# Recurrent heads with the sigmoid one pair ahead, gate matmuls two pairs ahead, outputs two by two, and a bf16 output projection gated behind the product

## The chip, the cores and the metric

The kernel runs on all 8 cores of one Trainium2 chip. Each core computes one batch element by itself; the cores exchange nothing. The metric is the device time in microseconds of the slowest core. TensorE is called PE here, VectorE DVE, ScalarE ACT, GpSimd POOL, and SyncE, which issues DMAs, SP.

## What is computed

Two trunk layers over 2048 latent tokens of width 1024, with a context of 256 tokens ahead of them. The even layer has four differential attention heads and four bidirectional HGRN2 heads (the recurrent heads here); the odd layer has gMLP and short-convolution groups. The parts that matter, from the reference:

```python
def hgrn_gates(f_raw, lb):
    f = lb + (1.0 - lb) * jax.nn.sigmoid(f_raw.astype(jnp.float32))
    return 1.0 - f, jnp.log(f)
...
        G = jnp.cumsum(gb, axis=2)
        A = jnp.einsum('bhtk,bhsk,bhtsk->bhts', qb, kb, decay)
        o = jnp.einsum('bhts,bhsv->bhtv', A, vb) + jnp.einsum('bhtk,bhkv->bhtv', qb * jnp.exp(G), S)
        S_new = jnp.exp(G_last[:, :, 0, :])[..., None] * S + jnp.einsum('bhsk,bhsv->bhkv', kb * jnp.exp(G_last - G), vb)
...
    y = jnp.concatenate([attn_out(o_al) * jax.nn.silu(pl[3]), hgrn_out(o_bl) * jax.nn.silu(pl[8])], axis=-1)
    x_new = x + gate * jnp.matmul(y, w_out)
```

`gate` is one number per output column, so it may be put on the columns of `w_out` before the product or on the product. The second layer does `x + gate * odd_mix(...)` on the result.

## The kernel before

Each engine has its own instruction stream, written out by hand, with semaphores between them; the order in each stream is that of the code. The stages on a core: adaLN and the input projection (to about 200 us), attention (to about 490 us), the gates of the recurrent heads, the recurrent heads (506 to 867 us), the tail (16 tiles of 128 tokens: first output projection, second layer's norm and projection, gMLP; to 1047 us), and the convolution with the second output projection.

**Recurrent heads.** Four heads, each of five pairs (`N_PAIRS` = 20). A pair is one block of the forward and one of the backward direction (d = 0 and 1), 512 tokens each, but 256 in pair 0 of a head, which is the context. `HGRN_STEP` lists per engine the names of the operations of one step s, and `step_events` says which pair a name belongs to. What the names do, for pair a:

- `f` on PE: the gate projection, 8 matmuls into bank d for each direction (L798). On ACT: Exp from that bank (L892).
- `ln` on ACT: Ln (L939), and in the kernel before also the Exp behind it (L943); together they make the sigmoid. `lf`: the log of f (L951).
- `scan` on DVE: the cumulated logs (L1077). `M` on ACT: small Exps of the chunk middles (L961, L965). `sub` on POOL: middles taken off (L1111). `E` on ACT: decays, two Exps for d = 0 and 1 into `Em` (L903) and two into PSUM (L907).
- `kg` on POOL: sigmoid times `Em` (L1119), for both directions. `qg` on DVE: q times the decay in PSUM (L1055).
- `T`: `kg` transposed by PE into bank 1 (L815) and copied by ACT (L929). `A`: kg with qg on PE (L826), masked by DVE (L1022).
- `U0`, `U1`: the two groups of four chunks of a pair. PE makes the updates (L846), DVE chains the states (L1042), POOL writes `Smid` (L1137).
- `O` on PE: an output block (L859, L865), squared by ACT (L990). `X` and `Y`: in steps with outputs the sum of squares by PE into bank 0 (L884) with Ln and Exp on ACT (L996, L998), else a q block (L806, copied at L977). `fin`: norm on DVE (L1082), gate on POOL (L1125).
- `ada`: a piece of the second adaLN on PE into bank 1 (L873) and its copy by ACT (L981), one per step in 16 steps; POOL then loads weights for a later one (L116). `v`: value projections (L777, 18 of them in the first steps).

A bank is written again only when its reader is done: PE waits on the semaphore `free<bank>`.

**First output projection.** `sp_joint` loads `even_w_out` as f32 in eight pieces through three staging buffers (L1179, L1190); DVE multiplies each by the gate and writes bf16 (`wo`, L1086), in the steps behind the last pair. `pe_tail` then makes 16 matmuls per tile (L1237); DVE adds x to each half of the product (L1336), ACT squares the row (L1298), POOL makes the reciprocal root (L1381, L1383), DVE scales (L1354), POOL shifts (L1387). `c_vn` of the tile two before, which PE needs (L1255), is the last thing on DVE in the loop (L1368), behind POOL's L1394.

## Time and profile before

| | us |
|---|---|
| median of 3 runs | 1226.88 (1225.52 to 1227.17) |
| the profiled execution, its own time | 1219.78 |
| its span on the slowest core (core 6) | 1218.6 |
| PE busy in the span | 1016.6 (83%) |
| ACT / DVE / POOL busy | 664.6 / 617.5 / 465.2 |

Busy shares are means over stages with different limits; the stages named above have to be read by windows. The granted clock of TensorE is a share of full speed (1.00 is 2.4 GHz, 0.50 is 1.2 GHz). In a timeline row the numbers are the start, the duration of the group of instructions, engine and line; in square brackets stands how long the engine had been idle before it and whom it waited for.

### The profile page before, as it was taken

Reading aid. Unit: us, or ns where it says so; the run is one execution under the profiler, and the core shown is the slowest. Engines: PE = TensorE matmul, PEld = TensorE weight load, DVE = VectorE, ACT = ScalarE, POOL = GpSimd, SP = SyncE. Lnnn points to the kernel's source line nnn. Section 1 sums busy time; section 2 is a strip of 40 time slices with the busy share of each in tenths; the row PEclk is TensorE's granted clock in tenths of the full one; section 3 lists DMA queues with packets and bytes.
Section 4 is the critical chain, followed back from the end, with each engine's and each line's share of the span. In section 5 each row is a group of like instructions: output and inputs, shape, how many; then the busy total and the mean of one; then the engine's idle time right before and its main releaser. Section 6 shows DMA issues by size and latency. Waiting matters only on the chain.

```text
span 1218.6 us, 21657 instructions; the slowest of 8 cores (1209.4 to 1218.6 us)
## 1 busy us (share of the span) xinstructions
PE 1016.6 (83%) x7453; PEld 530.2 (44%) x7453; DVE 617.5 (51%) x1379; ACT 664.6 (55%) x967; POOL 465.2 (38%) x475
## 2 busy tenths in 40 slices
PE   1589998999999999998766667643599997899998
PEld 0245454556555655443433333322244443344443
DVE  3359885334433344136646556563456665255343
ACT  1156666999999997444566656651244443222200
POOL 2269994111111111113646547462355553122100
PEclk9799999999999999998878879776799998899999
DMA  9961210700010000200521514109733334320167
GB/s 204 164 144 52 70 35 2 122 2 2 2 16 1 2 1 2 34 1 1 77 37 19 79 18 53 19 18 233 213 108 104 104 105 121 70 69 19 70 208 275
DMA packets 44796, 87.63 MB, mean 72 GB/s; under 512 B 4848, under 2 KB 29584, under 8 KB 43536
## 3 DMA queue, kind: packets, MB, share of 16 engines
q0 software_dynamic: 26544, 29.36, 16.7%
q1 hardware_dynamic: 18144, 56.89, 14.5%
q8 instruction: 60, 0.98, 0.3%
q14 instruction: 48, 0.39, 0.1%
HBM read 98.81 MB, written 16.79 MB: 95 GB/s over the span
## 4 chain that ended last, share of the span: by engine, by line
PE 68%; DVE 9%; issue 7%; DMA 6%; ACT 6%; POOL 4%; another core or an unknown queue 0%; DVEq 0%; ACTq 0%; POOLq 0%; SPq 0%
PE psum L464 13%; PE psum L1429 9%; PE psum L428 7%; PE psum L1264 7%; PE psum L798 6%; PE psum L1438 5%; DMA arena<-ada_w 3%; PE psum L777 3%; DMA arena<-even_w_out 2%; PE psum L787 2%; PE psum L272 2%; PE psum L275 2%; PE psum L286 2%; PE psum L280 2%; DVE arena L1368 2%
## 5 line engine op out<-in xcount | busy, mean ns | idle before, releaser
L479 ACT ACTIVATE arena<-psum 128x1024 bf16<-128x1024 f32 x288 | 265.9, 1103 | 7.9 <-PE psum L464 7.9
L464 PE MATMUL psum<-arena 128*128 128x129 bf16 x2304 | 183.0, 221 | 8.2 <-DVE arena L499 6.0
L464 PEld LDWEIGHTS psum<-arena 128*128 128x128 bf16 x2304 | 130.8, 98 | 76.5 <-issue 61.5
L428 PE MATMUL psum<-arena 64*128 64x512 bf16 x576 | 112.1, 386 | 2.8 <-ACT arena L479 1.6
L1429 PE MATMUL psum<-arena 128*128 128x512 bf16 x512 | 112.8, 384 | 0.0
L1042 DVE SCALAR_TENSOR_TENSOR arena<-arena,psum 128x128 f32<-128x128 f32 x272 | 73.2, 340 | 54.9 <-PE psum L846 54.6
L552 POOL TENSOR_TENSOR arena<-arena 128x4 f32<-128x4 f32 x16 | 16.1, 1009 | 216.8 <-DVE arena L521 216.8
L798 PE MATMUL psum<-arena 128*128 128x512 bf16 (+1 forms) x320 | 87.0, 439 | 6.1 <-ACT arena L977 4.3
L1137 POOL TENSOR_TENSOR arena<-arena 128x512 bf16<-128x512 f32 x64 | 66.4, 1058 | 58.9 <-DVE arena L1042 58.9
L1264 PE MATMUL psum<-arena 128*128 128x512 bf16 x384 | 87.8, 386 | 0.0
L1429 PEld LDWEIGHTS psum<-arena 128*128 128x128 bf16 x512 | 50.7, 99 | 61.7 <-issue 2.7
L1111 POOL TENSOR_TENSOR arena<-arena 128x256 f32<-128x256 f32 (+3 forms) x40 | 22.5, 583 | 136.8 <-ACT arena L961 136.8
L1237 PE MATMUL psum<-arena 128*128 128x512 bf16 x256 | 60.9, 394 | 8.5 <-POOL arena L1125 8.5
L846 PE MATMUL psum<-arena 64*128 64x128 bf16 x288 | 17.1, 248 | 53.6 <-ACT arena L929 46.3
L1524 POOL TENSOR_TENSOR arena<-arena 128x512 bf16<-128x512 f32 x16 | 26.1, 1629 | 92.7 <-DVE arena L1496 92.7
L798 PEld LDWEIGHTS psum<-arena 128*128 128x128 bf16 x320 | 35.3, 115 | 50.9 <-issue 34.3
L377 POOL TENSOR_TENSOR arena<-arena 128x1024 bf16<-128x1024 f32 x18 | 42.4, 2355 | 37.8 <-DVE arena L327 37.7
L1264 PEld LDWEIGHTS psum<-arena 128*128 128x128 bf16 x384 | 37.5, 99 | 43.3 <-issue 3.0
L389 POOL TENSOR_TENSOR arena<-arena 128x16 f32<-128x16 f32 (+1 forms) x18 | 50.0, 2777 | 14.6 <-DVE arena L344 14.6
L1438 PE MATMUL psum<-arena 128*128 128x512 bf16 x256 | 55.4, 379 | 0.0
L499 DVE COPY arena<-psum 128x390 f32<-128x390 f32 (+1 forms) x48 | 21.9, 512 | 62.8 <-PE psum L464 62.8
L1298 ACT ACTIVATE arena<-arena 128x1024 bf16<-128x1024 f32 x16 | 16.9, 1057 | 66.7 <-DVE arena L1336 66.7
(182 smaller groups left out, 1869.3 us busy)
## 6 DMA issues: line engine op xcount, KB each, us to landing
arena<-x SPq DMA_DIRECT2D x32, 512.0 KB, 4.9
out<-arena SPq DMA_DIRECT2D x32, 512.0 KB, 4.8
arena<-ada_w POOLq DMA_DIRECT2D x16, 512.0 KB, 6.9
arena<-out SPq DMA_DIRECT2D x16, 512.0 KB, 5.7
arena<-ada_w POOLq DMA_DIRECT2D x4, 1024.0 KB, 31.1
arena<-even_w_A POOLq DMA_DIRECT2D x4, 1024.0 KB, 57.3
arena<-even_w_out SPq DMA_DIRECT2D x8, 512.0 KB, 14.6
arena<-odd_w_D POOLq DMA_DIRECT2D x4, 1024.0 KB, 11.3
```

Of the source, the lines that this page charges most:

```text
L377: pool.tensor_tensor(out=k.xb[t % 2], in0=k.xt[t % 3], in1=k.bc[r][:, 0:D], op=ALU.add).then_inc(s["xb"], 1)
L389: pool.tensor_tensor(out=k.qrs[t % 2][:, lo:16], in0=k.qss[t % 2][:, lo:16], in1=k.mh[:, lo:16], op=ALU.pow).then_inc(s["qrs"], 1)
L428: mm = pe.matmul(k.bank(3 + 2 * (g % 2) + m), lhsT=k.qkT[rows, 4 + b // 4, j * 128:(j + 1) * 128], rhs=k.qkT[rows, b // 4, q0:q0 + 512], s ...
L464: mm = pe.matmul(acc_of(k, m, t)[:, 0:129], lhsT=k.Et[g % 3][:, m * 512 + t * 128:m * 512 + (t + 1) * 128], rhs=k.vaug[:, j, b // 4, 0:129 ...
L479: e = act.activation(out=k.Et[g % 3], in_=k.psum[:, 3 + 2 * (g % 2):5 + 2 * (g % 2), :].rearrange("p b n -> p (b n)"), func=AF.Exp)
L798: mm = pe.matmul(k.bank(u.bank)[:, 0:nt], lhsT=k.wB[h % 2][:, 1 + d, c, :], rhs=k.hT[:, c, t0:t0 + nt], start=(c == 0), stop=(c == 7))
L1042: dve.scalar_tensor_tensor(out=k.Vin[d][:, cn % 8, :], in0=k.Vin[d][:, c % 8, :], scalar=m_of(k, a, d, c), in1=pu, op0=ALU.mult, op1=ALU.a ...
L1137: pool.tensor_tensor(out=k.Smid[d][:, c0 - 4:c0, :], in0=k.Vin[d][:, c0 % 8:c0 % 8 + 4, :], in1=m_of(k, a, d, c0, 4).unsqueeze(2).to_broad ...
L1237: mm = pe.matmul(k.bank(u.bank), lhsT=k.yT[:, c, t * 128:(t + 1) * 128], rhs=k.o_wo[c][:, n * 512:(n + 1) * 512], start=(c == 0), stop=(c ...
L1264: mm = pe.matmul(k.bank(u.bank), lhsT=k.h1[:, c, i * 128:(i + 1) * 128], rhs=k.wC[:, g, c, :], start=(c == 0), stop=(c == 7))
L1429: mm = pe.matmul(k.bank(u.bank), lhsT=k.wD[j][:, g, c, :], rhs=k.h1[:, c, b * 512:(b + 1) * 512], start=(c == 0), stop=(c == 7))
L1438: mm = pe.matmul(k.bank(u.bank), lhsT=k.yT[:, c, i * 128:(i + 1) * 128], rhs=k.o_wo[c][:, n * 512:(n + 1) * 512], start=(c == 0), stop=(c ...
```

## The change

1. Order in the recurrent heads. ACT does `f`, `ln`, `exp` (now a name of its own) and `lf` of pair s + 1 in step s, direction 1 before 0. PE makes `f` of pair s + 2 in step s, in two halves: `f_ahead` (direction 1, bank 1) behind `ada`, and `f_last` (direction 0, bank 0) behind `U1`. `qg` and `kg` of pair s are done in step s, no longer in s + 1. `U1` follows in the same step on every engine. ACT's `ada` copy stands behind `E`. Steps run from -2; `ada` starts at step 2, and the v tiles are spread over steps -2 to 2.
2. Outputs of a head: two steps with two blocks each, (1, 4) and (2, 3), instead of three steps with 1, 2 and 1.
3. First output weights: POOL loads them as bf16 in two transfers in step 18, ahead of `odd_w_C`. DVE's multiply is gone from the heads. In the tail DVE multiplies each half of the product with the gate and adds x to the whole row in a third instruction; ACT and SP wait for that one.

```diff
-ADA_STEPS = tuple(range(3, 19))
+ADA_STEPS = tuple(range(2, 18))
...
-V_STEP = (-1, -1, 0, 0, 0, 0, 1, 1, 1, 1, 1, 1, 2, 2, 2, 2, 2, 2)
+V_STEP = (-2, -2, -2, -1, -1, -1, -1, 0, 0, 0, 0, 1, 1, 1, 1, 2, 2, 2)
 HGRN_STEP = {
-    "pe": ("O", "X", "T", "A", "U0", "Y", "ada", "mods", "f_next", "U1", "v"),
-    "act": ("f", "O", "ln", "lf", "X", "T", "M", "Y", "ada", "mods", "E"),
-    "dve": ("mods", "U1_prev", "qg", "A", "scan", "U0", "fin", "v", "wo"),
-    "pool": ("load", "kg", "U1_prev", "fin_prev", "sub", "U0", "ada"),
+    "pe": ("T", "A", "O", "U0", "X", "ada", "mods", "f_ahead", "Y", "U1", "f_last", "v"),
+    "act": ("f", "ln", "T", "M", "exp", "O", "E", "ada", "mods", "X", "Y", "lf"),
+    "dve": ("mods", "scan", "A", "U0", "U1", "qg", "fin", "v"),
+    "pool": ("sub", "U0", "kg", "load", "ada", "U1", "fin"),
 }
...
-    w.wait_ge(s["kg"], 2 * (a - 2) + d + 1)
+    w.wait_ge(s["kg"], 2 * (a - 1))
...
-            dve.tensor_tensor(out=k.o_wo[a], in0=k.o_stg[a % 3], in1=k.gate_bc[0], op=ALU.mult).then_inc(s["wo0"], 1)
...
+            if a == N_PAIRS - 2:
+                for d in range(2):
+                    u = of["f", N_PAIRS - 1, d]
+                    w.wait_ge(s["full%d" % u.bank], u.full)
...
+                load_wo0(k)
                 load_wC(k)
...
+def load_wo0(k):
+    for lo, hi in ((0, 6), (6, 8)):
+        k.pool.dma_start(out=k.o_wos[lo // 6], in_=k.ewout_d[lo * 128:hi * 128, :].rearrange("(c p) n -> p c n", p=128)).then_inc(k.s["wo0"], 16)
...
-                dve.tensor_tensor(out=k.xnew[t % 3][:, n * 512:(n + 1) * 512], in0=k.bank(u.bank), in1=k.o_xt[t % 2][:, n * 512:(n + 1) * 512], op=ALU.add).then_inc(s["free%d" % u.bank], 1)
+                dve.tensor_tensor(out=k.xnew[t % 3][:, n * 512:(n + 1) * 512], in0=k.bank(u.bank), in1=k.gate_bc[0][:, n * 512:(n + 1) * 512], op=ALU.mult).then_inc(s["free%d" % u.bank], 1)
+            w.wait_ge(s["oxt%d" % (t % 2)], 16 * (t // 2 + 1))
+            for u in us.o[t]:
+                w.wait_ge(s["free%d" % u.bank], u.after)
+            dve.tensor_tensor(out=k.xnew[t % 3], in0=k.xnew[t % 3], in1=k.o_xt[t % 2], op=ALU.add).then_inc(s["xnew"], 1)
```

How the instructions stand. On PE before, in step 8, from `U0` (L846) over `ada` (L873) and both halves of `f` (L798) to `U1` (L846):

```order
L846 MATMUL psum<-arena 128x128 [waits free1,S0,S1]
L846 MATMUL psum<-arena 128x128 x7
L873 MATMUL psum<-arena 128x1 [waits wa21]
L873 MATMUL psum<-arena 128x1 x15
L798 MATMUL psum<-arena 128x512 [waits free0]
L798 MATMUL psum<-arena 128x512 x7
L798 MATMUL psum<-arena 128x512 [waits free1]
L798 MATMUL psum<-arena 128x512 x7
L846 MATMUL psum<-arena 128x128 [waits S0,S1]
L846 MATMUL psum<-arena 128x128 x7
```

On PE in the change, the same step (L833 is U, L860 ada, L785 f, here of a short pair, L802 T):

```order
L833 MATMUL psum<-arena 128x128 [waits free1,S0,S1]
L833 MATMUL psum<-arena 128x128 x7
L860 MATMUL psum<-arena 128x1 [waits wa20]
L860 MATMUL psum<-arena 128x1 x15
L785 MATMUL psum<-arena 128x256 [waits wB0,free1]
L785 MATMUL psum<-arena 128x256 x7
L833 MATMUL psum<-arena 128x128 [waits S0,S1]
L833 MATMUL psum<-arena 128x128 x7
L785 MATMUL psum<-arena 128x256 [waits free0]
L785 MATMUL psum<-arena 128x256 x7
L802 MATMUL psum<-arena 128x128 [waits kg,free1]
```

`f` in bank 1 now stands directly behind `ada`, which has the same bank, and `U1` behind it; the other half of `f` has moved behind `U1`.

On ACT before, the same step's end (L961 and L965 are `M`, L981 the ada copy, L903 and L907 `E`, L892 the next `f`):

```order
L961 ACTIVATE arena<-arena 128x16 [waits S0,Smid0,S1,Smid1,G]
L965 ACTIVATE arena<-arena 128x1 [waits mid]
L981 COPY arena<-psum 128x2 [waits full1]
L903 ACTIVATE arena<-arena 128x512 [waits sub,kg]
L907 ACTIVATE psum<-arena 128x512 [waits free2]
L903 ACTIVATE arena<-arena 128x512 [waits sub,kg]
L907 ACTIVATE psum<-arena 128x512 [waits free3]
L892 ACTIVATE arena<-psum 128x512 [waits full0]
L892 ACTIVATE arena<-psum 128x512 [waits full1]
```

On ACT in the change, a step without outputs (L949 and L953 are `M`, L931 `exp`, L890 and L894 `E`, L969 the ada copy, L939 `lf`, L879 `f`):

```order
L949 ACTIVATE arena<-arena 128x16 [waits S0,Smid0,S1,Smid1,G]
L953 ACTIVATE arena<-arena 128x1 [waits mid]
L931 ACTIVATE arena<-arena 128x512 [waits sg_ln] x2
L890 ACTIVATE arena<-arena 128x512 [waits sub]
L894 ACTIVATE psum<-arena 128x512 [waits free2]
L890 ACTIVATE arena<-arena 128x512 [waits sub]
L894 ACTIVATE psum<-arena 128x512 [waits free3]
L969 COPY arena<-psum 128x2 [waits full1]
L939 ACTIVATE arena<-arena 128x512 [waits sg]
L939 ACTIVATE arena<-arena 128x512
L879 ACTIVATE arena<-psum 128x256 [waits kg,full1]
```

The copy that frees bank 1 has moved from ahead of the decays to behind them, and `exp` of the next pair stands between `M` and the decays.

On DVE in the tail, one tile before:

```order
L1336 TENSOR_TENSOR arena<-psum,arena 128x512 [waits oxt0,xst1,t_sum,full4]
L1336 TENSOR_TENSOR arena<-psum,arena 128x512 [waits full5]
L1348 SCALAR_TENSOR_TENSOR arena<-psum,arena 128x128 [waits c_u,full6]
L1348 SCALAR_TENSOR_TENSOR arena<-psum,arena 128x128 x3
L1354 SCALAR_TENSOR_TENSOR arena<-arena 128x1024 [waits xm,t_rstd]
```

and in the change:

```order
L1329 TENSOR_TENSOR arena<-psum,arena 128x512 [waits xst1,t_sum,full4]
L1329 TENSOR_TENSOR arena<-psum,arena 128x512 [waits full5]
L1333 TENSOR_TENSOR arena<-arena 128x1024 [waits oxt0,free4,free5]
L1345 SCALAR_TENSOR_TENSOR arena<-psum,arena 128x128 [waits c_u,full6]
L1345 SCALAR_TENSOR_TENSOR arena<-psum,arena 128x128 x3
L1351 SCALAR_TENSOR_TENSOR arena<-arena 128x1024 [waits xm,t_rstd]
```

A third instruction, 1024 wide and from SBUF alone, now stands between the two halves and the rest.

## Rows read from the trace of the kernel before

**Rows 1.** The page's first line.

```profile
span 1218.6 us, 21657 instructions; the slowest of 8 cores (1209.4 to 1218.6 us)
```

**Rows 2.** Timeline of ACT in the heads: M of pairs 4, 12 and 13.

```profile
586.56 0.23 ACT L961 ACTIVATE arena<-arena 128x16 f32<-128x16 f32 x1 [2.42 <-DVE arena L1077]
...
703.60 0.23 ACT L961 ACTIVATE arena<-arena 128x16 f32<-128x16 f32 x1
727.46 0.23 ACT L961 ACTIVATE arena<-arena 128x16 f32<-128x16 f32 x1 [1.58 <-DVE arena L1077]
```

**Rows 3.** Timeline of all engines in the heads, the pieces of a step.

```profile
677.98 3.61 PE L798 MATMUL psum<-arena 128*128 128x512 bf16 x16 [0.44 <-ACT arena L977]
683.09 0.60 ACT L990 ACTIVATE arena<-psum 128x512 f32<-128x512 f32 x1 [0.81 <-PE psum L865]
683.95 1.10 PE L884 MATMUL psum<-arena 128*128 128x512 f32 x2 [1.00 <-ACT arena L990]
...
704.06 0.61 PE L846 MATMUL psum<-arena 64*128 64x128 bf16 x8 [4.89 <-ACT arena L929]
707.60 6.44 PE L798 MATMUL psum<-arena 128*128 128x512 bf16 x16 [0.53 <-ACT arena L996]
...
802.78 0.29 ACT L965 ACTIVATE arena<-arena 128x1 f32<-128x1 f32 x1
803.61 0.72 ACT L903 ACTIVATE arena<-arena 128x512 f32<-128x512 f32 x1 [0.48 <-POOL arena L1111]
...
807.90 2.16 DVE L1042 SCALAR_TENSOR_TENSOR arena<-arena,psum 128x128 f32<-128x128 f32 x8 [1.80 <-PE psum L846]
809.11 1.14 ACT L943 ACTIVATE arena<-arena 128x512 f32<-128x512 f32 x2
809.98 1.28 DVE L1055 TENSOR_TENSOR arena<-arena,psum 128x512 bf16<-128x512 f32 x2
812.50 2.45 DVE L1077 TENSOR_TENSOR_SCAN arena<-arena 128x512 f32<-128x512 f32 x2
```

**Rows 4.** Timeline behind the last pair; last row: DMA view (KB, us to landing).

```profile
815.04 0.23 ACT L961 ACTIVATE arena<-arena 128x16 f32<-128x16 f32 x1 [2.50 <-DVE arena L1077]
...
827.65 1.58 DVE L1086 TENSOR_TENSOR arena<-arena 128x1024 bf16<-128x1024 f32 x1
842.86 1.23 DVE L1086 TENSOR_TENSOR arena<-arena 128x1024 bf16<-128x1024 f32 x1 [13.64 <-DMA arena<-even_w_out]
848.39 1.63 DVE L1042 SCALAR_TENSOR_TENSOR arena<-arena,psum 128x128 f32<-128x128 f32 x6
867.18 8.62 PE L1237 MATMUL psum<-arena 128*128 128x512 bf16 x32 [8.47 <-POOL arena L1125]
...
arena<-odd_w_C POOLq DMA_DIRECT2D x1, 3072.0 KB, 27.5
```

**Rows 5.** Tail: one window (busy us per engine), then timeline.

```profile
940.00:960.00 20.00, 19.50 (x114) 9.59 (x113) 13.41 (x25) 8.49 (x14) 10.46 (x11) 1.00 0.34 111
...
886.03 1.06 ACT L1298 ACTIVATE arena<-arena 128x1024 bf16<-128x1024 f32 x1 [4.92 <-DVE arena L1336]
...
943.17 1.67 DVE L1368 SCALAR_TENSOR_TENSOR arena<-arena 128x512 bf16<-128x512 f32 x1 [1.12 <-POOL arena L1394]
944.77 1.27 DVE L1336 TENSOR_TENSOR arena<-psum,arena 128x512 f32<-128x512 f32 x2
947.38 0.19 POOL L1381 TENSOR_SCALAR arena<-arena 128x1 f32<-128x1 f32 x1 [3.09 <-ACT arena L1298]
948.38 1.28 DVE L1354 SCALAR_TENSOR_TENSOR arena<-arena 128x1024 f32<-128x1024 f32 x1 [1.30 <-POOL arena L1383]
949.81 2.69 POOL L1387 TENSOR_TENSOR arena<-arena 128x1024 bf16<-128x1024 f32 x1 [1.53 <-DVE arena L1354]
...
1004.59 0.38 PE L1255 MATMUL psum<-arena 128*128 128x128 bf16 x4 [0.25 <-DVE arena L1368]
...
1015.61 1.06 ACT L1298 ACTIVATE arena<-arena 128x1024 bf16<-128x1024 f32 x1 [3.43 <-DVE arena L1336]
```

More of the change, by code:

```diff
@@ L659, in step_events @@
             yield "mods", 0, 0
-    elif name == "wo":
-        for c in range(8):
-            if s == N_PAIRS + c // 3:
-                yield "wo", c, 0
     elif name in ("X", "Y"):
@@ L679, in hgrn_order @@
             yield "gate", n // 4, n % 4 + 1
-    for s in range(-1, N_PAIRS + 5):
+    for s in range(-2, N_PAIRS + 2):
         for name in HGRN_STEP[engine]:
@@ L704, in step @@
         elif what == "f":
-            for d in range(2):
-                self.of["f", a, d] = bk.take(d)
+            self.of["f", a, i] = bk.take(i)
         elif what in ("T", "ada", "mods"):
@@ L791, in pe_hgrn @@
         elif what == "f":
+            u = of["f", a, i]
+            t0, nt = block_tokens(pair_blocks(p)[i])
             w.wait_ge(s["wB%d" % (h % 2)], 16 * (h // 2 + 1))
-            for d in range(2):
-                u = of["f", a, d]
-                t0, nt = block_tokens(pair_blocks(p)[d])
-                w.wait_ge(s["free%d" % u.bank], u.before)
-                for c in range(8):
-                    mm = pe.matmul(k.bank(u.bank)[:, 0:nt], lhsT=k.wB[h % 2][:, 1 + d, c, :], rhs=k.hT[:, c, t0:t0 + nt], start=(c == 0), stop=(c == 7))
-                mm.then_inc(s["full%d" % u.bank], 1)
+            w.wait_ge(s["free%d" % u.bank], u.before)
+            for c in range(8):
+                mm = pe.matmul(k.bank(u.bank)[:, 0:nt], lhsT=k.wB[h % 2][:, 1 + i, c, :], rhs=k.hT[:, c, t0:t0 + nt], start=(c == 0), stop=(c == 7))
+            mm.then_inc(s["full%d" % u.bank], 1)
         elif what == "q":
@@ L939, in act_hgrn @@
                 act.activation(out=sg, in_=sg, func=AF.Ln, bias=k.oneB[:, 0:1]).then_inc(s["sg_ln"], 1)
-            for d in range(2):
+        elif what == "exp":
+            for d in (1, 0):
                 sg = k.sig[par][d][:, 0:nt]
-                w.wait_ge(s["sg_ln"], 2 * a + d + 1)
+                w.wait_ge(s["sg_ln"], 2 * a + 2 - d)
                 act.activation(out=sg, in_=sg, func=AF.Exp, scale=-1.0).then_inc(s["sg"], 1)
@@ L1199, in sp_tail @@
     for t in range(N_TILES):
-        for u in us.o[t]:
-            w.wait_ge(s["free%d" % u.bank], u.after)
+        w.wait_ge(s["xnew"], t + 1)
         if t + 2 < N_TILES:
@@ L1205, in sp_tail @@
     for c in range(8):
-        if c < 3:
-            w.wait_ge(s["wo0"], 8)
-        else:
+        if c >= 3:
             w.wait_ge(s["wo1"], c - 2)
@@ L1230, in pe_tail @@
     w.wait_ge(s["fin"], 16)
+    w.wait_ge(s["wo0"], 32)
     for t in range(N_TILES + 3):
@@ L1640, in lay_out @@
     k.wC = AR.bf16(3, 8, 512)
+    STG = AR.top
     k.o_stg = [AR.f32(D) for _ in range(3)]
     assert AR.top <= 4 * NT
+    AR.top = STG
+    k.o_xt = [AR.f32(D) for _ in range(2)]
     AR.top = 0
@@ L1650, in lay_out @@
     assert AR.top <= WB
-    k.o_wo = []
     AR.top = WB
-    k.o_wo += [AR.bf16(D) for _ in range(6)]
+    k.o_wos = [AR.bf16(6, D)]
     AR.top = W2
-    k.o_wo += [AR.bf16(D) for _ in range(2)]
+    k.o_wos.append(AR.bf16(2, D))
+    k.o_wo = [k.o_wos[c // 6][:, c % 6, :] for c in range(8)]
     AR.top = MISC
@@ L1672, in lay_out @@
     AR.top = SG
-    k.o_xt = [AR.f32(D) for _ in range(2)]
+    AR.f32(2 * D)
     k.bc1 = AR.f32(2 * D)
```

85 lines of the change are left out of this document (36 added, 49 removed).

## The prediction

> **What bounds the kernel now.** I read the page first, then stretches by window, then the timeline of single steps. One profiled execution is the base: span 1218.6 us [rows 1], its own time 1219.8 us, 7.1 us below the median 1226.9 us of the runs shown; the sum below is a difference, laid on that median. Below 0.2% (2.5 us) a measurement of this kernel tells nothing from no change.
>
> Two places are touched. The recurrent heads run from about 506 us to 867 us. No engine is full there: in one head step the engines take turns. What I call M, the small Exp behind a pair's scans, marks the steps: it stands at 586.6 us for pair 4, at 703.6 and 727.5 us for pairs 12 and 13 [rows 2], at 815.0 us for pair 19 [rows 4]. So 15 pairs take 228.5 us, 76.2 a head and 15.2 a pair, and the pair behind the step with two outputs comes 23.9 us after its forerunner; the other four share the rest, 11 to 15 each. Behind the last pair, from 815.0 us to the first matmul of the tail at 867.2 us [rows 4], 52.1 us pass, and DVE stands 13.6 us of them for the even_w_out transfer alone.
>
> The tail of 16 tiles looks bound by PE, 19.50 us busy of 20 [rows 5]. It is not PE alone. Square starts at 886.03 us for tile 2 and at 1015.61 us for tile 15: 13 periods of 9.97 us. Follow one period in rows 5: L1368 (1.67) from 943.17 us, L1336 (1.27), Square (1.06 and the accumulator), POOL L1381 from 947.38 us, L1383, DVE L1354 (1.28) from 948.38 us, POOL L1387 (2.69) from 949.81 us, L1394, and L1368 again. Each starts when the one ahead ends. This ring through DVE, ACT and POOL closes in 9.93 us, and PE waits 0.25 us a tile for L1368 [rows 5]. Whatever goes into this ring is paid once a tile.
>
> **Heads, the new step.** The change takes the sigmoid (f, ln, exp, lf) of the next pair out of the chain: f, ln and exp are done a step early, so scan(s) meets a ready lf. But it moves two other things in. ACT now copies the ada result behind E (the decays), and PE's f_ahead (two pairs ahead, bank 1) waits for that copy, because ada fills the same bank. Behind f_ahead on PE stands U1; DVE takes U1 ahead of qg and of the next scan. The ring of a plain step is then, from the scan's end, with the durations of [rows 3]: M with its joint term 0.6 (0.23 in rows 4, 0.29, and the gaps); Exp of the next pair 1.14; E four instructions, two of 0.72 and two into PSUM a little shorter, 2.3; ada copy 0.2; f_ahead, eight of the sixteen matmuls of 3.61, so 1.8; U on PE to its first use 0.7; DVE U1 2.15, qg 1.28, scan 2.45; hand-overs 0.2. Sum 12.8 us. Beside it lies the ring through POOL, kg and ACT's next f, ln and T copy: kg(s) ends 7.8 us after M(s), and f 1.1, ln 1.3 and the copy 1.0 bring ACT to 11.9, which is under 12.8 and so not the end. Likewise lf(s+1), right behind the ada copy, is done at 5.8 and waits for nobody.
>
> The five steps of a head differ. I number them by s mod 5. Step 3: f_ahead is 256 wide, 12.8 - 0.8 = 12.0. Step 4: a q block (eight more matmuls of the f kind, 1.9 with its wait) stands before U1, and the Exp is short, 14.3. Step 0: short M and E, no qg, with the q block, 12.4. Step 1: two Squares (0.6 each), the second sum of squares on PE (1.1), two Ln/Exp pairs, then lf, the next f, ln and the T copy in a row on ACT, 14.9. Step 2: 12.8 + 1.2 + 1.1 + two fin on DVE 1.5 = 16.6. Together 70.2 us a head if TensorE runs at 2.4 GHz. Everything on PE in this ring doubles at 1.2 GHz, where the same sixteen matmuls took 6.44 us [rows 3]: about 11 us more, 81. Before, PE fell to the lower level after it had stood idle 4.9 us (the L846 row, [rows 3]); in the new step its longest gap, ahead of f_ahead, is 3.2 us by the same sum, and only in step 3. I take 72, 4.2 less than 76.2; both ends, 66 (if hand-overs overlap more than I think) and 81, are kept.
>
> From pair 4 to pair 19 it took 815.0 - 586.6 = 228.5 us. After: 3 x 72 = 216, less 2.4 since pair 18 has no f and no ada ahead of its U1: 213.6. **Saves 14.9.** At the front, the 18 v tiles keep PE full up to pair 3 in either order. New is only that ada starts one step sooner, so PE stands about 4.8 us before f_ahead of pair 4 while v tiles are still left: pair 4 starts 0 to 3 us later. **Costs 1.5.**
>
> **The last heads' drain.** The weights no longer pass DVE: the eight L1086 multiplies and their waits are gone. DVE's U1 of pair 19 was ready when the first multiply ended (827.65 + 1.58 = 829.2 us) and ran at 848.4 us [rows 4]: 19.1. The last fin then stood behind three more multiplies, which I put at 2.5. Given back: U1(19) now stands on PE behind two output blocks and two sums of squares, and A, O, U0 run in another order; I count 4.5. Next late is then the chain itself: T(19), output blocks (3,2),(3,3), U1(19), Smid, outputs (3,1),(3,4), fin, which I add up to 35 us from M(19) instead of 52.1. **Saves 17.1** (12 to 21).
>
> The bf16 weights come by POOL's queue in two transfers ahead of odd_w_C, issued behind kg(18), some 36 us before the first use, and no DVE work follows. The 3072 KB of odd_w_C landed in 27.5 us while even_w_out shared the engines [rows 4]; 2048 KB ahead of it should land in about 20. So it is hidden, and the three issues stand on POOL between waits. What is queued on POOL behind them is U1's Smid; it is not late at that point.
>
> **The tail.** The gate multiply takes the place of the add (psum and SBUF, 512 wide, same cost 0.68). New is one 1024-wide f32 add per tile between it and the Square, on the ring found above. Its price is not in the trace as such. The nearest row is L1086, also two f32 inputs from SBUF, 1024 wide: 1.23 alone and 1.58 beside POOL work [rows 4]. In the ring POOL is idle there, 3.09 us before L1381 [rows 5], so I take 1.23 plus 0.05. PE has only 0.25 us a tile of cover in the other direction and cannot hide it: the period goes to 11.2 us. Fifteen of sixteen tiles pay: **costs 19.2**. Bounds: 0 if PE were the bound after all, 16 x 1.63 = 26 if POOL collides. The Trainium skill (GPSIMD Engine Reference, 1. Specifications) says GpSimd shares its SBUF interfaces with VectorE and that DVE instructions with two SBUF inputs contend for them; L1086 at 1.58 against 1.23 agrees. By that rule alone the tail would cost up to 5 us more, if the add slid beside L1398.
>
> **Sum.** -14.9 + 1.5 - 17.1 + 19.2 = -11.3 us: 1208.5 for an execution like the profiled one, 1226.9 - 11.3 = **1215.6 us** for the median.
>
> **Rivals.**
> 1. *TensorE falls to 1.2 GHz in the new step; slower.* PE's work in a head is the same and its waits before f_ahead are new. At 81 us a head three heads cost 3 x 9 = 27 us more than I took: 1242.6. It decides at 75.8 us a head (11.3 / 3 above 72). For it: in the stage before, PE already fell again and again. Against: the gaps get shorter and more even. The Trainium skill (TensorE: Matmul & The Clock Gate, "HAM oscillation") warns that waits inside a loop make the clock swing between its two levels; the 6.44 and 3.61 us for the same matmuls agree. 0.15, and 0.08 for a mixture that ends within 0.2%.
> 2. *The heads' chain is shorter*, 66 us, because hand-overs overlap: 18 less, 1197.6. For it: a follower can start on the first of two halves (qg on the first decay, the scan on the first lf), and I counted most links at their full end. 0.20.
> 3. *The add hides in the tail*, since PE is 97% busy: 1215.6 - 17 = 1198.6. Against: the ring of rows 5 is closed. 0.08.
> 4. *The weight load doesn't leave the path:* 2048 KB and odd_w_C in one queue with x and the row constants land as late as before, and the tail starts where it did but for the heads: 1215.6 + 17.1 = 1232.7. Against: 36 us of lead. 0.07.
>
> **Chances and range.** The forecast 0.42 (its own range 1208 to 1224); rivals as above. Faster 0.42 + 0.20 + 0.08 = 0.70; same 0.08; slower 0.15 + 0.07 = 0.22. The range runs from rivals 2 and 3 to a head of 79 us: 1197 to 1237.
>
> **What would show it.** Right: M to M 12 to 17 us with no 23.9, ACT's ada copy behind the decays and f_ahead starting right after it; first tail matmul near 837 us, DVE without a wait for even_w_out; Square to Square 11.2 us in the tail, PE near 87% there. Wrong: a Square period near 9.9 (rival 3); L785 groups at 6.4 us with the clock near 0.5 (rival 1); PE waiting for wo0 (rival 4); f_ahead not waiting for ACT (rival 2).

## The result and the profile after

| | us |
|---|---|
| kernel before, median of 16 runs | 1226.21 |
| changed kernel, median of 16 runs | 1221.99 |
| ratio, with its 95% interval | 0.9966 (0.9954 to 0.9979) |
| changed kernel once more (e9), beside the kernel before | 1218.45 and 1224.30; 0.9950 (0.9931 to 0.9968) |
| profiled execution of the changed kernel, own time | 1221.21 |
| its span (core 4) | 1220.2 |
| forecast | 1215.6 (1197 to 1237), -11.3 |

The change makes the kernel faster by 4 to 6 us, not by 11. The sign and the range held; the size was too large by a factor of 1.9 to 2.7.

The profiled executions alone say something else: 1219.8 before, 1221.2 after, 1.4 us slower. So I read the same five marks on all eight cores of every profile: ACT's M of pairs 0, 4 and 19, and the first and the last Square of the tail. Medians over the eight cores, in us:

| kernel | M of pair 0 at | pair 0 to 4 | pair 4 to 19 | M(19) to first Square | first to last Square | last Square at |
|---|---|---|---|---|---|---|
| before | 513.8 | 72.5 | 228.3 | 57.7 | 140.6 | 1012.0 |
| changed | 527.5 | 68.8 | 218.3 | 38.3 | 162.5 | 1014.7 |
| changed again (e9) | 525.4 | 68.0 | 216.8 | 36.7 | 162.6 | 1011.1 |

That table is the result: the heads give back 10 to 11.5 us, the drain (from M of pair 19 to the first Square) 19 to 21, and the tail takes 22 of it away again. Up to M of pair 4 the changed kernel is late by 7 to 10 us. The row of the kernel before comes from one execution that was faster than most of its kind; what that does to the sum stands behind the prediction's terms below. M of pair 0 comes late because the scan of pair 0 now stands on DVE behind the casts of seven v tiles (lf of pair 0 is done at 514.5 us, its scan starts at 527.0); a part of that comes back up to pair 4, since those tiles are then done.

Now the rows. The page of the changed kernel, first line, and the f_ahead matmuls among its groups (busy, mean ns, idle before them):

```profile
span 1220.2 us, 21554 instructions; the slowest of 8 cores (1213.4 to 1220.2 us)
...
L785 PE MATMUL psum<-arena 128*128 128x512 bf16 (+1 forms) x306 | 79.2, 410 | 50.4 <-ACT arena L969 41.0
```

L969 is the copy of the ada product. The predicted new wait is there: 41.0 us of PE's idle time.

ACT's timeline: M of pair 4, M and ada copy in a step of the third kind (s mod 5 = 3), and M of the pairs behind two steps with two outputs, and of pair 19.

```profile
597.91 0.23 ACT L949 ACTIVATE arena<-arena 128x16 f32<-128x16 f32 x1 [2.37 <-DVE arena L1065]
...
660.24 0.23 ACT L949 ACTIVATE arena<-arena 128x16 f32<-128x16 f32 x1 [3.12 <-DVE arena L1065]
664.07 0.15 ACT L969 COPY arena<-psum 128x2 f32<-128x2 f32 x1
673.19 0.23 ACT L949 ACTIVATE arena<-arena 128x16 f32<-128x16 f32 x1 [2.43 <-DVE arena L1065]
...
714.69 0.24 ACT L949 ACTIVATE arena<-arena 128x16 f32<-128x16 f32 x1
731.65 0.23 ACT L949 ACTIVATE arena<-arena 128x16 f32<-128x16 f32 x1 [3.12 <-DVE arena L1065]
...
816.17 0.23 ACT L949 ACTIVATE arena<-arena 128x16 f32<-128x16 f32 x1 [1.91 <-DVE arena L1065]
```

From pair 4 to pair 19: 816.17 - 597.91 = 218.3 us where [rows 2] and [rows 4] give 228.5. The 23.9 us step of [rows 2] is gone; the longest is 17.0 to 18.3, the shortest of a whole head 12.7 to 13.0.

PE's timeline at the front and in two heads. Rows 1 and 2: the second q block (L793) in steps 0 and 1. Row 3: f_ahead (L785) in step 2. Rows 4 and 5, and 7 and 8: f_ahead and a sum of squares (L871) in the same step of two heads. Row 6: f_ahead of a step of the third kind, 256 wide.

```profile
531.11 1.89 PE L793 MATMUL psum<-arena 128*128 128x512 bf16 x8 [1.34 <-ACT arena L965]
...
550.41 3.23 PE L793 MATMUL psum<-arena 128*128 128x512 bf16 x8 [2.58 <-ACT arena L965]
...
571.01 3.19 PE L785 MATMUL psum<-arena 128*128 128x512 bf16 x7 [4.82 <-ACT arena L969]
...
631.15 3.19 PE L785 MATMUL psum<-arena 128*128 128x512 bf16 x7 [1.59 <-ACT arena L969]
634.13 1.91 PE L871 MATMUL psum<-arena 128*128 128x512 f32 x2
...
664.36 1.87 PE L785 MATMUL psum<-arena 128*128 128x256 bf16 x8 [6.00 <-ACT arena L969]
...
706.27 1.67 PE L785 MATMUL psum<-arena 128*128 128x512 bf16 x7 [1.44 <-ACT arena L969]
707.77 1.02 PE L871 MATMUL psum<-arena 128*128 128x512 f32 x2
```

Seven f_ahead matmuls took 3.19 us at 631 us and 1.67 us at 706 us: PE was at 1.2 GHz the first time (granted clock 0.50) and at 2.4 GHz the second (1.00), behind almost the same waits. The step around the first is 16.3 us long (M at 625.68, next at 641.94), around the second 13.7 (700.96, 714.69), and the step behind the first is 18.3 us, behind the second 17.0: a fall of the clock costs 2.5 us in its own step and 1.3 in the next. Row 6 is a wait of 6.00 us where my sum had 3.2; its eight matmuls of half width took 1.87 us at a granted clock of 0.50.

The drain and the transfers: DVE's second half of U1 of pair 19, the tail's first matmul on PE, the landing of the bf16 weights (KB, us).

```profile
832.07 1.64 DVE L1030 SCALAR_TENSOR_TENSOR arena<-arena,psum 128x128 f32<-128x128 f32 x6 [1.12 <-PE psum L833]
...
846.78 3.62 PE L1232 MATMUL psum<-arena 128*128 128x512 bf16 x8 [4.39 <-POOL arena L1114]
...
arena<-even_w_out POOLq DMA_DIRECT2D x1, 1536.0 KB, 20.7
arena<-even_w_out POOLq DMA_DIRECT2D x1, 512.0 KB, 26.4
```

U1 of pair 19 ran 16 us behind M(19) where it ran 33 us behind it in [rows 4]; the weights, issued at 811.7 and 812.6 us and so behind kg of pair 18 (L1108, to 811.8 us), landed some 8 us before their use. From 816.17 to 846.78 us it is 30.6 us, before 52.1.

The tail: one window (busy us of PE, PEld, DVE, ACT, POOL, then clock, DMA share, GB/s), and the timeline of a period. L1329 is the gate product, L1333 the new add, L1291 Square.

```profile
940.00:960.00 20.00, 16.49 (x99) 8.23 (x100) 12.97 (x22) 7.61 (x14) 10.29 (x10) 1.00 0.34 105
...
939.39 1.06 ACT L1291 ACTIVATE arena<-arena 128x1024 bf16<-128x1024 f32 x1 [6.07 <-DVE arena L1333]
...
946.69 1.67 DVE L1365 SCALAR_TENSOR_TENSOR arena<-arena 128x512 bf16<-128x512 f32 x1 [1.92 <-POOL arena L1391]
948.28 1.27 DVE L1329 TENSOR_TENSOR arena<-psum,arena 128x512 f32<-128x512 f32 x2
948.51 0.38 PE L1249 MATMUL psum<-arena 128*128 128x128 bf16 x4 [1.85 <-DVE arena L1365]
949.66 1.23 DVE L1333 TENSOR_TENSOR arena<-arena 128x1024 f32<-128x1024 f32 x1
950.92 1.06 ACT L1291 ACTIVATE arena<-arena 128x1024 bf16<-128x1024 f32 x1 [6.36 <-DVE arena L1333]
```

This is the chain of [rows 5] with L1333 between product and Square. Most periods are 11.24 us (this one is 11.53). PE is busy 16.49 of 20 us instead of 19.50 and waits 1.85 us for L1365 where it waited 0.25.

### The profile page after: what moved, and what is told of

The parts are those of the page before. It is cut to its first block, busy times and chain, and to the rows that moved or that the text cites. A ratio compares the mean times of both kernels' runs of the same rounds, so it can differ in the third digit from the quotient of the medians.

```text
span 1220.2 us, 21554 instructions; the slowest of 8 cores (1213.4 to 1220.2 us)
## 1 busy us (share of the span) xinstructions
PE 1001.7 (82%) x7381; PEld 527.7 (43%) x7453; DVE 640.7 (53%) x1387; ACT 659.8 (54%) x967; POOL 472.8 (39%) x477
## 4 chain that ended last, share of the span: by engine, by line
PE 64%; DVE 10%; issue 9%; ACT 7%; DMA 5%; POOL 3%; another core or an unknown queue 0%; DVEq 0%; ACTq 0%; POOLq 0%; SPq 0%
PE psum L464 13%; PE psum L1426 9%; PE psum L428 7%; PE psum L1435 5%; PE psum L785 4%; PE psum L1258 4%; DMA arena<-ada_w 3%; DVE arena L1065 3%; PE psum L765 3%; PE psum L775 2%; PE psum L272 2%; PE psum L275 2%; PE psum L1232 2%; PE psum L286 2%; DMA arena<-x 2%
## 5 line engine op out<-in xcount | busy, mean ns | idle before, releaser
L785 PE MATMUL psum<-arena 128*128 128x512 bf16 (+1 forms) x306 | 79.2, 410 | 50.4 <-ACT arena L969 41.0
L1291 ACT ACTIVATE arena<-arena 128x1024 bf16<-128x1024 f32 x16 | 16.9, 1057 | 101.8 <-DVE arena L1333 101.8
L785 PEld LDWEIGHTS psum<-arena 128*128 128x128 bf16 x320 | 32.5, 109 | 86.1 <-issue 63.3
L1065 DVE TENSOR_TENSOR_SCAN arena<-arena 128x512 f32<-128x512 f32 (+1 forms) x40 | 57.3, 1472 | 0.3
## 6 DMA issues: line engine op xcount, KB each, us to landing
arena<-odd_w_D POOLq DMA_DIRECT2D x4, 1024.0 KB, 12.4
```

The costliest lines, as they stand in the source:

```text
L785: mm = pe.matmul(k.bank(u.bank)[:, 0:nt], lhsT=k.wB[h % 2][:, 1 + i, c, :], rhs=k.hT[:, c, t0:t0 + nt], start=(c == 0), stop=(c == 7))
L1065: dve.tensor_tensor_scan(out=H, data0=k.smask[:, 0:nt], data1=H, initial=first, op0=ALU.mult, op1=ALU.add).then_inc(s["G"], 1)
```

## The experiments

Each is the changed kernel with a small edit, unless it says otherwise. Ratios are to the kernel before on the same chip, and the experiments ran on four chips, so ratios are compared and not times. The changed kernel itself has 0.9950 to 0.9966; "against it" is the difference of the ratios times 1225 us. This is the table by stages, medians of the eight cores as above:

| run | time, ratio (95%) | pair 0 to 4 | 4 to 19 | to first Square | first to last Square |
|---|---|---|---|---|---|
| e1 no gate | 1203.53, 0.9834 (0.9811 to 0.9856) | 68.0 | 217.5 | 35.3 | 146.3 |
| e2 weights alone | 1227.45, 1.0017 (1.0003 to 1.0031) | 72.5 | 229.9 | 38.7 | 160.8 |
| e3 ada early | 1203.94, 0.9833 (0.9814 to 0.9853) | 64.3 | 206.2 | 37.7 | 162.4 |
| e4 U1 first | 1207.99, 0.9863 (0.9839 to 0.9886) | 65.9 | 209.0 | 36.4 | 163.6 |
| e5 front | 1213.86, 0.9927 (0.9909 to 0.9944) | 64.4 | 217.5 | 37.5 | 162.0 |
| e6 gate on weights | 1202.72, 0.9837 (0.9813 to 0.9861) | 68.0 | 216.4 | 39.8 | 145.5 |
| e7 all four | 1188.15, 0.9712 (0.9691 to 0.9734) | 62.1 | 209.0 | 39.0 | 144.4 |
| e8 three | 1182.13, 0.9655 (0.9633 to 0.9676) | 60.0 | 205.6 | 39.2 | 145.9 |
| e10 third x | 1182.65, 0.9642 (0.9630 to 0.9655) | 60.0 | 206.0 | 39.7 | 145.3 |
| e11 three again | 1184.62, 0.9664 (0.9650 to 0.9678) | 60.0 | 205.6 | 39.6 | 145.4 |

**e1: is the new add on the tail's ring?** The add of x goes back to PSUM, the gate product and the third instruction go, and ACT and SP wait as in the kernel before. This kernel leaves out the gate of the first output product, so it computes something else. The main lines:

```diff
-                dve.tensor_tensor(out=k.xnew[t % 3][:, n * 512:(n + 1) * 512], in0=k.bank(u.bank), in1=k.gate_bc[0][:, n * 512:(n + 1) * 512], op=ALU.mult).then_inc(s["free%d" % u.bank], 1)
...
-            dve.tensor_tensor(out=k.xnew[t % 3], in0=k.xnew[t % 3], in1=k.o_xt[t % 2], op=ALU.add).then_inc(s["xnew"], 1)
+                dve.tensor_tensor(out=k.xnew[t % 3][:, n * 512:(n + 1) * 512], in0=k.bank(u.bank), in1=k.o_xt[t % 2][:, n * 512:(n + 1) * 512], op=ALU.add).then_inc(s["free%d" % u.bank], 1)
```

> The changed kernel with the tail's product and add of before put back: each half of x is added to the product in PSUM, the gate multiply behind the first output product is left out (the gate of that layer is computed but not applied), and the third DVE instruction of each tile with it. Ring theory: DVE's 1024-wide add lies on the ring DVE, ACT, POOL that sets the tail's period (Square to Square 11.24 us in the changed kernel's trace). Without it the period goes back to about 9.95 us and the last 15 periods give back 19 to 22 us, first tail matmul to the end about 352 instead of 373.4 us; the time about 1201 us, 20 to 21 below the changed kernel. Rival (PE is the bound and the add is beside it): the period was 11.24 for another reason (bf16 weights, or the tail's other work); it stays over 11 and the time falls by under 4 us.

ACT's timeline of e1, two Squares in a row, and DVE's third add of x (L1331):

```profile
940.36 1.06 ACT L1293 ACTIVATE arena<-arena 128x1024 bf16<-128x1024 f32 x1 [3.71 <-DVE arena L1331]
950.29 1.06 ACT L1293 ACTIVATE arena<-arena 128x1024 bf16<-128x1024 f32 x1 [3.43 <-DVE arena L1331]
...
867.09 1.29 DVE L1331 TENSOR_TENSOR arena<-psum,arena 128x512 f32<-128x512 f32 x2 [7.52 <-DMA arena<-x]
```

The period is 9.93 us again. So the ring theory holds and PE was no bound in the changed tail. The sixteen tiles gave back 16.2 us of the 22, the time 14 to 16 against the changed kernel, under my 20 to 21; from the first tail matmul to the end it is 357.8 us, not 352. The second period of the tail, which holds the wait for x, is 11.4 us long (median of the cores) where the kernel before has 6.3. e10 takes that up.

**e2: the weights part alone, in the kernel before.** The old order of the heads, the new weights, product and add. Against the kernel before, the main lines:

```diff
-    "dve": ("mods", "U1_prev", "qg", "A", "scan", "U0", "fin", "v", "wo"),
+    "dve": ("mods", "U1_prev", "qg", "A", "scan", "U0", "fin", "v"),
...
+                load_wo0(k)
                 load_wC(k)
...
-                dve.tensor_tensor(out=k.xnew[t % 3][:, n * 512:(n + 1) * 512], in0=k.bank(u.bank), in1=k.o_xt[t % 2][:, n * 512:(n + 1) * 512], op=ALU.add).then_inc(s["free%d" % u.bank], 1)
+                dve.tensor_tensor(out=k.xnew[t % 3][:, n * 512:(n + 1) * 512], in0=k.bank(u.bank), in1=k.gate_bc[0][:, n * 512:(n + 1) * 512], op=ALU.mult).then_inc(s["free%d" % u.bank], 1)
...
+            dve.tensor_tensor(out=k.xnew[t % 3], in0=k.xnew[t % 3], in1=k.o_xt[t % 2], op=ALU.add).then_inc(s["xnew"], 1)
```

> The kernel before with the third part of the change alone: the first output weights come as bf16 by POOL's queue, the gate stands behind the product, one more 1024-wide add per tail tile; the heads keep their old order. Theory: heads as before (pair 4 to pair 19 228 us), the way from M of pair 19 to the first tail matmul falls from 52.1 us to 31 to 35 (19.1 us of it was U1 of pair 19 behind the first weight multiply, 2.5 the last fin behind three more), the tail costs 19 to 22 us, and the two cancel: within 3 us of the kernel before. Rival A (the shorter drain is due to the new order of the last steps): the drain stays at 40 us or more, the time is 8 to 15 us above the kernel before. Rival B (the transfer of the bf16 weights is late without the new order's lead): PE waits for the weights at the tail's first matmul.

PE's timeline of e2, the tail's first matmul; M(19) stands at 821.2 us on this core. Then POOL's timeline: the issues of the weights (L1166) and kg of pair 18 (L1116), whose M stands at 804.5 us; last, the same kg in the kernel before, with M at 802.5 us:

```profile
850.70 1.86 PE L1232 MATMUL psum<-arena 128*128 128x512 bf16 x4 [4.01 <-POOL arena L1122]
...
810.95 1.59 POOL L1166 DMA_DIRECT2D arena<-even_w_out  x2 [2.84 <-PE psum L794]
813.13 2.51 POOL L1116 TENSOR_TENSOR arena<-arena 128x512 bf16<-128x512 f32 x2
...
806.04 2.49 POOL L1119 TENSOR_TENSOR arena<-arena 128x512 bf16<-128x512 f32 x2
```

Both rivals fall. The way to the first Square is 38.7 us with the old order and 38.3 or 36.7 (e9) with the new one: the gain of the drain comes from the weights, and the order is worth 2 us of it at most. The tail costs 20.2 us (160.8 - 140.6). In the old order the loads are issued ahead of kg of pair 18, behind a wait for PE: kg starts 8.6 us behind its M and not 3.6, and the last step, M of pair 18 to M of pair 19, takes 15.6 us on seven cores and 16.7 on one where the kernel before has 12.6. In the changed kernel the issues stand behind kg, and that price is not paid. Together e2 is +0.17%. Even without those 3 us, drain and tail alone (-19.0 and +20.2) do not pay for themselves; what the change gains, it gains by the heads.

**e3 and e4: two ways to take the new wait out of the heads' ring.** e3 puts the ada product behind A and its copy behind T; e4 puts U1 ahead of f_ahead.

```diff
-    "pe": ("T", "A", "O", "U0", "X", "ada", "mods", "f_ahead", "Y", "U1", "f_last", "v"),
-    "act": ("f", "ln", "T", "M", "exp", "O", "E", "ada", "mods", "X", "Y", "lf"),
+    "pe": ("T", "A", "ada", "O", "U0", "X", "mods", "f_ahead", "Y", "U1", "f_last", "v"),
+    "act": ("f", "ln", "T", "ada", "M", "exp", "O", "E", "mods", "X", "Y", "lf"),
```

> The changed kernel with the ada product right behind A on PE and its copy on ACT right behind the T copy, ahead of M and the decays; all else the same. It frees the PSUM bank that the ada product and f_ahead share before the four E instructions instead of after them. Theory: in the changed kernel PE waits 41 us in 16 steps for that copy, and f_ahead and U1 and so the next scan stand behind it; a plain step (s mod 5 = 3, M to M 12.8 us) falls to 10.5 to 11, a head from 72.8 to 64 to 68, pair 4 to pair 19 from 218 to 195 to 207 us, the time falls by 8 to 20 us. Rival (the ring behind POOL, kg and ACT's f, ln and T copy is as long, about 11.9 us a plain step): a step falls by under 1 us, the heads by under 10 in all. Second rival (the order of ACT, with the copy ahead of M, waits for PE's ada product and delays M itself): no gain or a loss.

```diff
-    "pe": ("T", "A", "O", "U0", "X", "ada", "mods", "f_ahead", "Y", "U1", "f_last", "v"),
+    "pe": ("T", "A", "O", "U0", "X", "ada", "mods", "U1", "f_ahead", "Y", "f_last", "v"),
```

> The changed kernel with U1 ahead of f_ahead on PE; all else the same. U1 uses other banks than the ada product, so U1 and what follows on DVE (U1, qg, the next scan) no longer stand behind the ada copy. Theory: the ring of a plain step loses the ada copy (0.2) and f_ahead (1.8 us at the high clock, 3.2 at the low one), 12.8 to 10.8 us or to the second ring of about 11.9; a head from 72.8 to 64 to 69, the time falls by 8 to 18 us. What U1 needs instead is the second pair of decays from ACT, or POOL's share; if that is what comes last the gain is under 5 us. Rival (f_ahead, now behind U1, becomes late for ACT's next f): the waits move to ACT's f and the step stays over 12.3.

ACT's timeline of e3 around the step of the third kind (M at 660.24 us in the changed kernel, 647.98 here), then PE's U1 (L833) in it:

```profile
645.29 0.16 ACT L969 COPY arena<-psum 128x2 f32<-128x2 f32 x1 [0.78 <-PE psum L860]
647.98 0.23 ACT L949 ACTIVATE arena<-arena 128x16 f32<-128x16 f32 x1 [2.53 <-DVE arena L1065]
658.75 0.16 ACT L969 COPY arena<-psum 128x2 f32<-128x2 f32 x1 [0.80 <-PE psum L860]
659.31 0.23 ACT L949 ACTIVATE arena<-arena 128x16 f32<-128x16 f32 x1 [0.40 <-DVE arena L1065]
...
651.27 0.61 PE L833 MATMUL psum<-arena 64*128 64x128 bf16 x8 [4.16 <-DVE arena L1030]
```

The copy now stands ahead of M, and M to M falls from 13.0 to 11.3 us. From pair 4 to pair 19 it is 206.2 us instead of 217 to 218, and 14 to 16 us of time are gone. So the wait for the copy behind E was on the path, and cost more than the change had won in the heads. PE now waits in this step for DVE's read of U0's banks (4.16 us), and DVE is the engine that is full: 10.29 us busy of 11.33. e4 reaches 209.0 by the other way. In both, the time lies in the theory's span (8 to 20, 8 to 18); the plain step is 11.3, a little over its 10.5 to 11 and under the 11.9 of the ring through POOL and ACT, so that ring is not what ends it.

**e5: the front.** In steps 0 and 1 ACT copies the first q block ahead of M, Exp and E.

```diff
-        for name in HGRN_STEP[engine]:
+        names = HGRN_STEP[engine]
+        if engine == "act" and s in (0, 1):
+            names = ("f", "ln", "T", "X", "M", "exp", "O", "E", "ada", "mods", "Y", "lf")
+        for name in names:
```

> The changed kernel with one move: in steps 0 and 1 ACT copies the first q block right behind the T copy, ahead of M, the Exp of the next pair and E. Theory: in the changed kernel PE waits there for that copy before the second q block, 1.34 us in step 0 and 2.58 us in step 1, behind which PE runs the block at 1.2 GHz (3.23 instead of 1.89 us). From M of pair 0 to M of pair 4 it takes 68 to 71 us on the eight cores; it should be 62 to 66, and the time 3 to 6 us below the changed kernel's. Rival (what sets the front is the ada copy of steps 2 and 3, PE's 9.2 us of waits, or DVE's scans): the waits only move, M of pair 4 comes under 1.5 us earlier.

PE's timeline of e5, the second q blocks of steps 0 and 1 (no bracket: no wait):

```profile
525.92 1.89 PE L796 MATMUL psum<-arena 128*128 128x512 bf16 x8
...
542.48 1.89 PE L796 MATMUL psum<-arena 128*128 128x512 bf16 x8
```

Both waits and the fall of the clock behind the second are gone. Pair 0 to pair 4 takes 64.4 us instead of 68.0 to 68.8, and the time is 3 to 5 us lower: the theory, at its lower end. By the ratios alone this is barely apart from e9 (0.9909 to 0.9944 against 0.9931 to 0.9968); the stage shows it. The front's excess is thus found for about half; the other half is the ada wait of steps 2 and 3, since e3 brings the same stage to 64.3 and both together (e8) to 60.0.

**e6: the same transfer, the gate on the weights.** DVE multiplies the landed bf16 tiles in place; the tail adds x straight to each half of the product again. The new lines on DVE:

```diff
+        elif what == "wo":
+            w.wait_ge(s["gate_bc"], 16)
+            w.wait_ge(s["wo0%d" % (a // 6)], 16)
+            dve.tensor_tensor(out=k.o_wo[a], in0=k.o_wo[a], in1=k.gate_bc[0], op=ALU.mult).then_inc(s["wog"], 1)
```

> The changed kernel with the gate put back on the weights, but as bf16 in place: DVE multiplies the eight landed bf16 weight tiles by the gate behind the heads' last work (six in step 20, two in step 21), and the tail adds x straight to the product as before. Theory: eight 1024-wide products of bf16 by f32 at 1.2 to 1.6 us lie on DVE beside PE's last output blocks and cost 0 to 5 us before the first tail matmul (M of pair 19 to the first Square 38.4 us, then up to 43); the tail's period goes from 11.25 to 9.95 us and gives 19 to 22 us. The time 15 to 21 us below the changed kernel's, 1201 to 1207. Rival (the multiplies take U1 or the last fin behind them again, as in the kernel before): the way to the first Square is 50 us or more and the time falls by under 10 us.

DVE's timeline of e6, six of the eight multiplies:

```profile
836.69 5.58 DVE L1078 TENSOR_TENSOR arena<-arena 128x1024 bf16<-128x1024 bf16 x4
...
843.51 3.89 DVE L1078 TENSOR_TENSOR arena<-arena 128x1024 bf16<-128x1024 bf16 x2
```

Eight products once, 1.4 to 1.9 us each and mostly beside other engines' work, cost 1.5 to 3 us up to the first Square; sixteen adds of 1.23 us in the ring cost 17 from the first to the last Square (162.5 against 145.5). Against the changed kernel 14 to 16 us: the theory, just under its low end by the ratio.

**e7 and e8: do the gains add?** e7 has the edits of e3, e4, e5 and e6; e8 leaves out that of e4. The line that differs, e7 (-) and e8 (+):

```diff
-    "pe": ("T", "A", "ada", "O", "U0", "X", "mods", "U1", "f_ahead", "Y", "f_last", "v"),
+    "pe": ("T", "A", "ada", "O", "U0", "X", "mods", "f_ahead", "Y", "U1", "f_last", "v"),
```

> All four edits on the changed kernel: ada product and copy early, U1 ahead of f_ahead, the first q copy early in steps 0 and 1, and the gate on the bf16 weights. Theory: early ada alone gave 18 us, U1 first alone 14, but both shorten the same ring, of which the second ring (POOL, kg, ACT's f, ln and T copy) stays at about 11.5 us a plain step, so together they give 20 to 25; front 3 to 6, tail 15 to 21: 1172 to 1184 us. Rival (the rings add): 1165 to 1171. Rival (both edits meet in the same wait and the second ring is already the bound): 1184 to 1190.

> The kernel with all four edits but without the move of U1: f_ahead stands ahead of U1 again. Theory: in the kernel with all four, PE waits 30 us of 12 steps for DVE's read of U0's banks before U1, which the early U1 brought on itself; early ada alone had heads of 206 us from pair 4 to pair 19, all four have 209. So this one comes back to 206 and the time falls from 1188 to 1182 to 1186 us. Rival (the single savings add, 18 for early ada, 19 for the gate, 8 for the front): 1174 to 1179 us. Rival (U1 is not the cause): 1187 to 1191 us.

PE's longest waits in e7 between 500 and 800 us (us in total, times, longest), and the first of them in e8:

```profile
PE psum L840 <- DVE arena L1037: 30.1, 12, 4.5
PE psum L867 <- ACT arena L923: 24.7, 16, 2.1
...
PE psum L840 <- DVE arena L1037: 22.6, 6, 5.3
```

In e7 U1 (L840) stands on PE before DVE (L1037) has read U0's updates, and PE waits 30.1 us in 12 steps with f_ahead behind it; with f_ahead ahead of U1 (e8) the same wait is 22.6 us in 6 steps. My theory for e7 missed (1172 to 1184); it was the third case, that both edits meet in the same ring, and worse: e8 without the move of U1 is 7 us faster (0.9655 against 0.9712). Its edits do add: e3, e5 and e6 alone are worth 14 to 16, 3 to 5 and 14 to 16 us against the changed kernel, 31 to 37 together; e8 has 36 to 38. The lower times I had put on the "adding" rival came from single gains that I took too large. e8 computes all that the reference asks for and is 3.4% faster than the kernel before and 3% faster than the changed one.

**e9: the changed kernel once more.**

> The changed kernel once more, unchanged, on the same chip and against the same runs of the kernel before: the base to which the others are compared. 1220 to 1223 us; from M of pair 4 to M of pair 19 214 to 221 us, from M of pair 0 to pair 4 68 to 71 us on its cores.

1218.45 us (1216.25 to 1220.42): lower than the expected 1220 to 1223, with the stages as expected (pair 4 to 19 214.3 to 220.8 us, pair 0 to 4 67.7 to 70.8 on its cores). The kernel before gave 1224.30 beside it.

**e10 and e11: the wait for x in the tail.** e11 is e8 once more. e10 is e8 with a third buffer, so that x of tile 2 is loaded before the tail; the tail's loads and adds go round three buffers.

```diff
-    for t in range(2):
+    for t in range(3):
         sp.dma_start(out=k.o_xt[t], in_=k.x_d[t * 128:(t + 1) * 128, :]).then_inc(s["oxt%d" % t], 16)
...
-    k.o_xt = [AR.f32(D) for _ in range(2)]
+    k.o_xt = [AR.f32(D) for _ in range(3)]
```

> The kernel with three edits (ada product early, first q copy early in steps 0 and 1, gate on the bf16 weights) and a third buffer for x in the tail, so that the x of tile 2 is loaded ahead of the tail with the first two and not behind tile 0. Theory: in that kernel DVE waits 6.7 us for the DMA of x at tile 2, and 7.5 us in the kernel without the gate, because that load starts behind tile 0 while odd_w_C's 3 MB, now moved behind the bf16 weights, is still on its way (47 us from issue to landing); the sixteen tiles take 144 to 149 us from first to last Square where the kernel before took 140.6. With the third buffer they take 140 to 143, and the time falls from 1182 to 1176 to 1179 us. Rival (the transfer of odd_w_C itself is what is late, PE then waits for wC): the wait moves and the time falls by under 2 us.

> The kernel with three edits once more, unchanged, as the base of the one with the third x buffer on the same chip: 1180 to 1184 us, first to last Square 145 to 149 us.

DVE's waits at its add L1342 between 815 and 890 us, of e8:

```profile
DVE arena L1342 <- DMA arena<-x: 6.7, 1, 6.7
DVE arena L1342 <- PE psum L1243: 5.0, 4, 2.5
```

and of e10, where the wait for x no longer appears:

```profile
DVE arena L1342 <- PE psum L1243: 8.9, 4, 2.8
```

The wait for the DMA is gone and the sixteen tiles take 145.3 us as before (145.4): a part of it went to PE, and the rest was no loss. The theory of e10 falls. Neither did wC become late, as its rival had it. The sixteen tiles take 145 us and not the 140.6 of the kernel before, though the steady period is the same 9.93. The periods of e11 (medians of the cores) place the 4.8 us: the second takes 9.2 us instead of 6.3, the third 10.7 instead of 10.3, and three later ones 10.7, 10.2 and 10.3 instead of 9.9. What lengthens them stays open. The two medians differ by 2 us, and their intervals overlap; I take no gain from it.

## Why the prediction was right in sign and wrong in size

- **Bounds of the kernel before: right.** The heads' turn-taking and the ring through DVE, ACT and POOL in the tail were what the change met. e1 shows the second, e3 and e4 the first.
- **Heads, "Saves 14.9": 10.0 to 11.5.** The mechanism is the one described: copy behind E, f_ahead behind the copy. Step by step: third kind 12.0 predicted and 12.7 to 13.0 measured, then 14.3 and 14.5, 12.4 and 13.3, 14.9 and 13.7 or 16.3, 16.6 and 17.0 to 18.3. The best head on this core (pair 9 to 14) takes 71.2 us against 70.2 in the sum, but one with a fallen clock 75.3. On three cores pair 4 to 19 takes 214.3 us, all but the forecast 213.6; on the others one or two heads hold a fall, and it takes 218.3 or 220.8. The failed link is "its longest gap, ahead of f_ahead, is 3.2 us ... and only in step 3": it is 6.00 us, and PE fell to 1.2 GHz behind it and in steps with shorter gaps too. Rival 1 came true in part, at about 4 us a head that holds a fall (75.3 against 71.2), not at 9 us in every head.
- **Front, "Costs 1.5": 7 to 10, the largest miss.** "The 18 v tiles keep PE full up to pair 3 in either order" is the step that failed. PE's stream has v tiles, but they stand behind the second q block of the step, and that waits for ACT's copy, which waits behind M, Exp and E. From f of pair 0 (PE's first L785 at 508.86 us, before 506.34) to M of pair 4 it took 89.0 us in the profiled execution, before 80.2: 8.8 instead of 1.5. PE stood idle 19.3 us of these 89.0, before 12.9 of 80.2; the rest is 2.4 us more busy time. I had looked at how much work there is, not at what stands at the head of the queue. The ada wait in step 2 was in the forecast with its 4.8 us (row: 4.82), and I let it vanish behind v tiles that were not in front of it; it was followed by a 1.2 GHz block. e5 shows the first part, e3 the second.
- **Drain, "Saves 17.1": 19 to 21.5.** Of the 4.5 us "given back" by the new order 1.7 were there: U1 of pair 19 ran 15.9 us behind M(19), where the row of before without the multiplies gives 14.2 (829.2 - 815.0). And from U1 to the tail's first matmul it is 14.7 us instead of 18.8, so the last fin gained 4.1 where I had put 2.5; the trace of before has DVE wait for even_w_out three times, 13.64, 3.16 and 7.81 us, and I had counted the first alone as a wait. 19.1 - 1.7 + 4.1 is the 21.5 of this core.
- **Tail, "Costs 19.2": 22.** The period is right (11.24 us against 11.2, the add 1.23 us). The first four periods cost 6.8 us more than before where fifteen equal shares would have given them 5.1, and the eleven behind them 15.2 instead of 14.1, since two of these are 11.5 and 11.6 us long. e1 and e6 get back only 16 to 17 of the 22. Next to POOL's L1384, that ran from 858.28 to 860.62 us, the add took longer:

```profile
859.44 2.27 DVE L1333 TENSOR_TENSOR arena<-arena 128x1024 f32<-128x1024 f32 x1
```

  2.27 against 1.23 us: 1.04 us more for 1.18 us beside L1384, and the same on all eight cores in both profiles of the changed kernel. The Trainium skill (GPSIMD Engine Reference, 1. Specifications) says that GpSimd shares its SBUF interfaces with VectorE; the row agrees. In the later tiles of this core the add takes 1.22 to 1.23 us, and the upper bound of 26 falls; rival 3 falls with the period.
- **Sum.** By the middle of both profiles of the changed kernel: front +8.5 (forecast +1.5), heads -10.8 (-14.9), drain -20.2 (-17.1), tail +22.0 (+19.2), that is -0.5 us at the last Square of a middle core and not -11.3 (medians don't add exactly; the table's own last column gives +2.7 and -0.9). The measured 4 to 6 us are more than that, for two reasons. The profiled execution of the kernel before was a fast one: the mean of its eight spans is 1214.0 us, 2.5 below the 1216.5 of its executions beside e9. And the time is that of the slowest of eight cores, where a second effect of 2.6 us adds, below. That the range held owes something to both.

Rival 2 (66 us a head) did not occur but was nearly to be had: e8's 205.6 us from pair 4 to pair 19 are 68.5 us a head. Rival 4 fell, the weights were 8 us early. A price that no rival had is that of the scans beside POOL, below.
